# Second block's mixer: chunks of x, B, C and dt in reverse order, heads 8 to 15 first, some work moved from VectorE to ScalarE

## The chip, the cores and the metric

The kernel runs on one core of one Trainium2 chip. The metric is the time of one execution on the device in microseconds; a kernel is told by the median of its runs.

## What is computed

Four layers run one after the other on a sequence of 256 rows of width 1024: two of a first block, two of a second. Each layer is a mixer and a gated feed-forward. The change touches the mixer of the second block alone, so it runs twice in an execution:

```python
def hybrid_mixer(h, w_in, conv_w, conv_b, dt_bias, a_log, d_skip, ssm_norm, w_out, cos, sin):
    bsz, s, _ = h.shape
    proj = h @ w_in
    q, k, v, z, xbc, dt = jnp.split(proj, [Q_END, K_END, V_END, Z_END, XBC_END], axis=-1)
    ...
    attn = dilated_attention(q, k, v).reshape(bsz, s, ATTN_WIDTH).astype(h.dtype)
    xbc = jax.nn.silu(causal_depthwise_conv(xbc, conv_w, conv_b))
    xs, bm, cm = jnp.split(xbc, [SSM_INNER, SSM_INNER + SSM_GROUPS * D_STATE], axis=-1)
    ...
    dt = jax.nn.softplus(dt.astype(jnp.float32) + dt_bias.astype(jnp.float32))
    a_neg = -jnp.exp(a_log.astype(jnp.float32))
    y = ssd_chunked(xs, dt, a_neg, bm, cm) + d_skip.astype(jnp.float32)[:, None] * xs.astype(jnp.float32)
    y = y.reshape(bsz, s, SSM_INNER).astype(h.dtype) * jax.nn.silu(z)
    gsize = SSM_INNER // SSM_GROUPS
    y = rmsnorm(y.reshape(bsz, s, SSM_GROUPS, gsize), ssm_norm.reshape(SSM_GROUPS, gsize))
    y = y.reshape(bsz, s, SSM_INNER)
    return jnp.concatenate([attn, y], axis=-1) @ w_out
```

`ssd_chunked` is the state space part with 16 heads in two groups of 8. Per head, the weights exp(cs_l − cs_s) times the product C·B, below the diagonal, times dt times x give y, where cs is the running sum of dt·a. With 256 rows this is three blocks of 128 by 128 per head: two on the diagonal and one below.

## The kernel before, in words

Every weight matrix comes from memory in slots of two (or four) tiles of 128 rows; six slots form a ring (`RING`, L25). Each slot is split in two halves that TensorE can multiply in one pass each: ScalarE writes the high half w_hi (L927), VectorE the low half w_lo (L1273), and TensorE makes three sweeps over the slot (L519, L522, L525). All other products and the transposes go to four PSUM banks `misc`, in turn, so an item can only start when the reader of the item four places earlier is done (`bank_of`, L596).

All engines run lists that are written out by hand. TensorE's is the string `order` in `plan_b` (L171): names with a number like xd0 or z1 are slots of the weights, all others are small items. The ones that matter here: S and PT and O are the scores, transposed weights and outputs of the attention; xT0 to xT5 are the transposes of the 12 tiles of x, B and C (two tiles each) ahead of the convolution; xsT the transposes back; cb the products C·B; cs the running sums of dt·a; cr0 to cr7 the sums spread over a block, for a pair of heads; y0 to y7 the outputs for a pair; ssT the transposes of the result for w_out. ScalarE and VectorE work down their lists in `body_b` (L1135 and L1564), and ahead of an item they split all slots up to five past it (`split_until`, `LOOK`, L273). So a small instruction on ScalarE often has a w_hi ahead of it, and one on VectorE a w_lo, which waits for that w_hi.

The projection for x, B, C and dt is four chunks of 388 columns, xd0 to xd3, in that order; dt stands in the last 16 columns, so its softplus (L1191 to L1194 on ScalarE, L1620 to L1632 on VectorE) comes late, behind the attention. `channels` copies a transposed pair of tiles from PSUM (L1156), `convolve` applies the four taps on VectorE: two instructions for the last tap and the bias (L1587), six for the others (L1592). `conv_silu` follows on ScalarE (L1161). The x part is transposed back, copied (L1200) and scaled by dt on VectorE (L1642), and multiplied by D on GpSimd (L1852). For each pair of heads VectorE subtracts and clips the exponents of the two diagonal blocks (four instructions, L1673), ScalarE takes exponentials (two of the block below with a bias, L1222; two over both heads' diagonal blocks, L1226), VectorE multiplies by the masked C·B (L1702), TensorE forms y (L788 to L791), VectorE adds x·D (L1661). The exponents of a pair live in one of three buffers.

## Time and profile before

| | |
|---|---|
| median of 3 runs | 1524.75 us (1524.16 to 1525.41) |
| the profiled execution | 1523.84 us, its span 1522.0 us |
| TensorE busy | 1466.7 us, 96% of the span |
| VectorE busy | 954.1 us, 63% |
| ScalarE busy | 784.2 us, 52% |
| GpSimd busy | 89.0 us, 6% |
| TensorE's granted clock over the run | 0.995 |
| chain of work that ended last | TensorE 81%, VectorE 12%, ScalarE 4% |

Busy time is the share in which an engine has an instruction in work; for TensorE, whose instructions overlap, their ends are modelled. The mixers of the second block lie at about 817 to 985 us and 1166 to 1334 us of the span and show the same times in both layers. Times in rows are from the start of the span.

### The profile page before, as it was taken

To read this page: it belongs to the slowest core of one execution; us is meant where nothing else is said; L and a number is where in the kernel's file an instruction comes from. 1 tells how busy PE (TensorE), PEld (TensorE's weight loads), DVE (VectorE), ACT (ScalarE), POOL (GpSimd) and SP (SyncE) were. 2 spreads that over 40 slices of the span, in tenths; PEclk is the share of its full clock that TensorE was granted. 3 is DMA by queue.
4 is the path that set the end of the run, shared out by engine and by line. 5 is a ranking of instruction groups with operands and counts; after the bars stand their busy time and mean duration, and the time that the engine had idled before them with its cause. 6 is when DMAs were issued, how large, how long until landed. Compare 5 with 4: busy or idle time off the path is not lost.

```text
span 1522.0 us, 19420 instructions
## 1 busy us (share of the span) xinstructions
PE 1466.7 (96%) x7525; PEld 1252.1 (82%) x7525; DVE 954.1 (63%) x1352; ACT 784.2 (52%) x1226; POOL 89.0 (6%) x94
## 2 busy tenths in 40 slices
PE   4989999999999899999999999999999998999997
PEld 4878888888888788888888988888888987888886
DVE  5586776555466787555555697755555588755554
ACT  4666445444367544554444675644445575554442
POOL 0031200000002120000000010000000001000000
PEclk9999999999999999999999999999999999999999
DMA  7743365666465434566654343466554343455651
GB/s 220 228 141 111 97 182 179 205 187 188 141 198 168 124 125 138 164 196 209 188 186 133 115 142 110 142 205 202 187 186 146 111 140 112 152 190 185 190 187 50
DMA packets 180332, 245.86 MB, mean 162 GB/s; under 512 B 21008, under 2 KB 131984, under 8 KB 180240
## 3 DMA queue, kind: packets, MB, share of 16 engines
q1 hardware_dynamic: 180240, 244.61, 51.4%
q8 instruction: 60, 0.98, 0.3%
q14 instruction: 32, 0.26, 0.0%
HBM read 243.52 MB, written 1.05 MB: 161 GB/s over the span
## 4 chain that ended last, share of the span: by engine, by line
PE 81%; DVE 12%; ACT 4%; issue 1%; SPq 1%; DMA 1%; POOL 0%; POOLq 0%; ACTq 0%; DVEq 0%
PE acc L525 14%; PE acc L519 14%; PE acc L522 14%; PE misc L519 10%; PE misc L525 10%; PE misc L522 10%; DVE w_lo L1273 4%; DVE arena L1592 2%; PE misc L613 2%; PE misc L708 2%; PE misc L837 1%; ACT w_hi L927 1%; ACT arena L990 1%; PE misc L779 1%; PE misc L623 1%
## 5 line engine op out<-in xcount | busy, mean ns | idle before, releaser
L1273 DVE TENSOR_TENSOR w_lo<-w_raw,w_hi 128x1024 fp32r<-128x1024 f32 (+3 forms) x472 | 561.3, 1200 | 342.2 <-ACT w_hi L927 340.6
L927 ACT ACTIVATE w_hi<-w_raw 128x1024 fp32r<-128x1024 f32 (+3 forms) x472 | 480.2, 1028 | 297.6 <-PE misc L525 164.1
L519 PE MATMUL acc<-w_hi,h_hi 128*128 128x512 f32 (+3 forms) x832 | 208.8, 374 | 10.1 <-ACT h_hi L962 10.1
L525 PE MATMUL acc<-w_hi,h_lo 128*128 128x512 f32 (+3 forms) x832 | 201.4, 365 | 1.4 <-DVE arena L1568 1.4
L522 PE MATMUL acc<-w_lo,h_hi 128*128 128x512 f32 (+3 forms) x832 | 201.2, 364 | 0.0
L519 PE MATMUL misc<-w_hi,h_hi 128*128 128x512 f32 x640 | 175.5, 396 | 0.0
L522 PE MATMUL misc<-w_lo,h_hi 128*128 128x512 f32 x640 | 171.5, 390 | 0.0
L525 PE MATMUL misc<-w_hi,h_lo 128*128 128x512 f32 x640 | 171.5, 390 | 0.0
L519 PEld LDWEIGHTS acc<-w_hi,h_hi 128*128 128x128 f32 x832 | 143.0, 189 | 32.3 <-ACT h_hi L962 10.5
L525 PEld LDWEIGHTS acc<-w_hi,h_lo 128*128 128x128 f32 x832 | 148.4, 189 | 23.2 <-DVE arena L1568 1.7
L522 PEld LDWEIGHTS acc<-w_lo,h_hi 128*128 128x128 f32 x832 | 148.5, 189 | 21.9
L525 PEld LDWEIGHTS misc<-w_hi,h_lo 128*128 128x128 f32 x640 | 120.2, 188 | 25.8
L522 PEld LDWEIGHTS misc<-w_lo,h_hi 128*128 128x128 f32 x640 | 120.1, 188 | 25.7
L519 PEld LDWEIGHTS misc<-w_hi,h_hi 128*128 128x128 f32 x640 | 117.2, 188 | 22.3
L519 PE MATMUL acc<-w_hi,st_hi 128*128 128x512 f32 (+1 forms) x456 | 124.8, 390 | 0.0
L525 PE MATMUL acc<-w_hi,st_lo 128*128 128x512 f32 (+1 forms) x456 | 123.1, 387 | 0.0
L522 PE MATMUL acc<-w_lo,st_hi 128*128 128x512 f32 (+1 forms) x456 | 123.1, 387 | 0.0
L522 PEld LDWEIGHTS acc<-w_lo,st_hi 128*128 128x128 f32 x456 | 85.4, 188 | 17.0
L525 PEld LDWEIGHTS acc<-w_hi,st_lo 128*128 128x128 f32 x456 | 85.4, 188 | 17.0
L519 PEld LDWEIGHTS acc<-w_hi,st_hi 128*128 128x128 f32 x456 | 84.2, 188 | 15.6
L613 PE MATMUL misc<-const,arena 128*128 128x128 f32 (+1 forms) x444 | 62.2, 284 | 13.0 <-DVE arena L1490 10.7
L1018 ACT ACTIVATE st_hi<-misc 128x512 fp32r<-128x512 f32 x44 | 26.3, 599 | 91.8 <-PE misc L837 91.8
(194 smaller groups left out, 1261.3 us busy)
## 6 DMA issues: line engine op xcount, KB each, us to landing
w_raw<-in_w_in SPq DMA_DIRECT2D x92, 512.0 KB, 3.7
w_raw<-in_w_gate SPq DMA_DIRECT2D x176, 256.0 KB, 2.9
w_raw<-in_w_up SPq DMA_DIRECT2D x176, 256.0 KB, 3.1
w_raw<-in_w_down SPq DMA_DIRECT2D x88, 512.0 KB, 3.5
w_raw<-in_w_out SPq DMA_DIRECT2D x40, 512.0 KB, 3.5
w_raw<-in_w_in SPq DMA_DIRECT2D x32, 388.0 KB, 3.1
w_raw<-in_w_in SPq DMA_DIRECT2D x16, 336.0 KB, 3.4
w_raw<-in_w_proj_a SPq DMA_DIRECT2D x8, 512.0 KB, 4.3
```

The source lines that it names most:

```text
L519: pe.matmul(dst, st[0][:, k, t * P:(t + 1) * P], rhs, start=first, stop=False)
L522: pe.matmul(dst, st[0][:, k, t * P:(t + 1) * P], rhs, start=False, stop=False)
L525: return pe.matmul(dst, st[1][:, k, t * P:(t + 1) * P], rhs, start=False, stop=last)
L613: tr = pe.transpose(b[0:n, i * P:(i + 1) * P], src, ident)
L623: mm = pe.matmul(b[:, i * keys:(i + 1) * keys], qk[0:d, hd, nq * P:(nq + 1) * P], qk[0:d, HB + hd // group, 0:keys], start=True, stop=True)
L708: mm = pe.matmul(b[:, n * P:(n + 1) * P], keys, queries, start=True, stop=True)
L779: mm = pe.matmul(b[:, n * P:(n + 1) * P], bc(a, [P, P]), tri, start=True, stop=True)
L837: tr = pe.transpose(misc[0][:, at:at + P], f_act[:, t, kk * P:(kk + 1) * P], ident)
L927: act.activation(w_hi[:, g % RING, 0:w], w_raw[:, g % RING, 0:w], ACT.Copy)\
L1018: act.activation(st_hi[:, at:at + 2, :].rearrange("p k t -> p (k t)"), misc[0][:, :], ACT.Copy)\
L1273: dve.tensor_tensor(w_lo[:, g % RING, 0:w], w_raw[:, g % RING, 0:w], w_hi[:, g % RING, 0:w].bitcast(F32), ALU.subtract)\
L1592: dve.scalar_tensor_tensor(out=cv[:, k, :], in0=xc[:, k, tap:tap + T], scalar=conv[:, 12 * tap + k:12 * tap + k + 1], in1=cv[:, k, :], op0 ...
```

## The change

The chunks are computed as xd3, xd2, xd1, xd0, z1, z0; the pairs of heads run 4, 5, 6, 7, 0, 1, 2, 3 (`PAIRS`); the sums (ssT2, ssT3) of the second group come before those of the first, and w_out's slots are taken in that order. Softplus moves up into the attention, ahead of the copy of PT4. A scaling of x by dt is left out: log(dt) is added to the exponents instead, as a bias of ScalarE's exponentials, of which there are now four per pair for the diagonal blocks. VectorE's four instructions per pair for the exponents become one minimum of PSUM with cs. The last tap and the bias of the convolution move to ScalarE, which applies them straight from PSUM. The product with D moves from GpSimd into VectorE's sum for y, two instructions for a pair instead of one. The exponentials of pairs 4, 5 and 6 stand ahead of the copy of xd0 and of all SiLUs.

```diff
--- before.py
+++ after.py
     order = """
-        nT0 nT1 qkv0 nT2 nT3 qkv0 qkv1 qkv1 cvT0 cvT1 qkv2 qkv2 xd0 xd0 qkT0 qkT1 qkT2 qkT3 qkT4 xd0 S0 S1 xd0
-        xd1 PT0 S2 xd1 xT0 O0 PT1 S3 xd1 O1 PT2 S4 xd1 xd2 O2 PT3 S5 xd2 xT1 O3 PT4 xd2 xT2 O4 PT5 xd2 O5
-        xd3 attT0 attT1 xd3 xT3 xd3 xd3 z0 xT4 xT5 z0 z0 xsT0 xsT1 xsT2 xsT3 z0 z1 cb0 cb1 cs cr0 cr1
-        z1 y0 cr2 z1 y1 cr3 z1 y2 cr4 wo0 y3 cr5 wo0 y4 cr6 wo1 y5 cr7 ssT0 ssT1 wo1 y6 y7 wo0 wo0 wo1
-        ssT2 ssT3 wo1 wo0 wo0 wo1 mT0 mT1 wo1 mT2 mT3"""
+        nT0 nT1 qkv0 nT2 nT3 qkv0 qkv1 qkv1 cvT0 cvT1 qkv2 qkv2 xd3 xd3 qkT0 qkT1 qkT2 qkT3 qkT4 xd3 S0 S1 xd3
+        xd2 PT0 S2 xd2 xT5 O0 PT1 S3 xd2 O1 PT2 S4 xd2 xd1 O2 PT3 S5 xd1 xT4 O3 PT4 xd1 O4 PT5 xd1 O5
+        xd0 attT0 attT1 cs xd0 xT3 xT2 cr4 xd0 cr5 cr6 xd0 z1 xT1 xT0 z1 z1 cb0 cb1 xsT1 xsT3 z1 y4 cr7
+        z0 y5 cr0 xsT0 xsT2 z0 y6 cr1 z0 y7 cr2 z0 wo0 y0 cr3 wo0 y1 ssT2 ssT3 wo1 y2 wo1 y3
+        wo0 wo0 wo1 ssT0 ssT1 wo1 wo0 wo0 wo1 mT0 mT1 wo1 mT2 mT3"""
 ...
+PAIRS = (4, 5, 6, 7, 0, 1, 2, 3)
 ...
                     b = wait_bank(layer, f"xT{i}")
                     act.activation(xc[:, 2 * i:2 * i + 2, TAPS - 1:], b[:, :].rearrange("p (k t) -> p k t", k=2),
-                                   ACT.Copy).then_inc(*AC.mark(f"xT{i}"))
+                                   ACT.Copy).then_inc(*AC.mark())
+                    if i == 5:
+                        act.wait_ge(*DV_.at(layer, "cvT1"))
+                    for k in (2 * i, 2 * i + 1):
+                        act.activation(cv[:, k, :], b[:, (k % 2) * T:(k % 2 + 1) * T], ACT.Identity,
+                                       scale=conv[:, 36 + k:37 + k], bias=conv[:, 48 + k:49 + k])\
+                            .then_inc(*AC.mark(f"xT{i}"))
 
                 def conv_silu(g):
-                    act.wait_ge(*DV_.at(layer, f"conv{2 * g + 1}"))
+                    act.wait_ge(*DV_.at(layer, f"conv{2 * g}"))
                     act.activation(cv[:, 4 * g:4 * g + 4, :], cv[:, 4 * g:4 * g + 4, :], ACT.Silu)\
                         .then_inc(*AC.mark(f"conv_silu{g}"))
 ...
+                def decays(hp):
+
+                    j = PAIRS.index(hp)
                     b = wait_bank(layer, f"cr{hp}")
                     act.wait_ge(*DV_.at(layer, f"cr{hp}"))
-                    E = Ex[hp % 3]
+                    E = Ex[j % 3]
                     for u in range(2):
+                        hd = 2 * hp + u
                         act.activation(E[:, u, P:2 * P], b[:, (2 * u + 1) * P:(2 * u + 2) * P], ACT.Exp,
-                                       bias=ncx[:, 2 * hp + u:2 * hp + u + 1]).then_inc(*AC.mark(f"cr{hp}"))
-                    both = E.rearrange("p u (b t) -> p u b t", b=3)
-                    for c in (0, 2):
-                        act.activation(both[:, :, c, :], both[:, :, c, :], ACT.Exp).then_inc(*AC.mark(f"ex{hp}"))
-                    if hp == 5:
-                        split_until(layer, ORD[1].before["misc", "cr6"] + LOOK)
-                        group_squares(0)
+                                       bias=ncx[:, hd:hd + 1]).then_inc(*AC.mark(f"cr{hp}"))
+                    for u in range(2):
+                        hd = 2 * hp + u
+                        for part, bias in ((0, dt_v[:, hd:hd + 1]), (2, dt_v[:, 16 + hd:17 + hd])):
+                            v = E[:, u, part * P:(part + 1) * P]
+                            act.activation(v, v, ACT.Exp, bias=bias).then_inc(*AC.mark(f"ex{hp}"))
+
+                softmax(layer, 0)
+                softmax(layer, 1)
+                mixed(3)
+                act.wait_ge(*DV_.at(layer, "pad"))
+                turned_weights(layer, 0)
+                softmax(layer, 2)
+                channels(5)
+                turned_weights(layer, 1)
+                softmax(layer, 3)
+                turned_weights(layer, 2)
+                softmax(layer, 4)
+                mixed(2)
+                turned_weights(layer, 3)
+                softmax(layer, 5)
+                act.wait_ge(*DV_.at(layer, "dt_u"))
+                act.activation(dt_v, dt_v, ACT.Exp).then_inc(*AC.mark())
+                act.activation(ea, prm[:, 16:32], ACT.Exp).then_inc(*AC.mark())
+                act.wait_ge(*AC.now(layer))
+                act.activation(dt_v, dt_v, ACT.Ln, bias=1.0).then_inc(*AC.mark("dt_ln"))
+                channels(4)
+                turned_weights(layer, 4)
+                turned_weights(layer, 5)
+                mixed(1)
+                operand(layer, "attT0")
+                operand(layer, "attT1")
+                act.wait_ge(*DV_.at(layer, "dt"))
+                act.activation(dt_v, dt_m, ACT.Ln).then_inc(*AC.mark("log_dt"))
+                channels(3)
+                channels(2)
+                decays(4)
+                decays(5)
+                decays(6)
+                mixed(0)
+                conv_silu(2)
+                channels(1)
+                channels(0)
+                conv_silu(1)
+                turned_states(1)
+                turned_states(3)
+                conv_silu(0)
+                copy_product(layer, "z1", lambda t: zs[:, t, 512:1024], ACT.Silu, "x")
+                decays(7)
+                decays(0)
+                turned_states(0)
+                turned_states(2)
+                decays(1)
+                split_until(layer, ORD[1].before["misc", "cr2"] + LOOK)
+                group_squares(1)
+                decays(2)
+                copy_product(layer, "z0", lambda t: zs[:, t, 0:512], rms="x")
+                decays(3)
 ...
+                def exponents(hp):
+
+                    j = PAIRS.index(hp)
+                    b = wait_bank(layer, f"cr{hp}")
+                    if j >= 3:
+                        dve.wait_ge(*PE.at(layer, f"y{PAIRS[j - 3]}"))
+                    diagonal = Ex[j % 3].rearrange("p u (b t) -> p u b t", b=3)[:, :, 0:3:2, :]
+                    own = cs[:, 0:32].rearrange("p (t h a) -> p h t a", t=NT, a=1)[:, 2 * hp:2 * hp + 2, :, :]
+                    dve.tensor_tensor(diagonal, b[:, :].rearrange("p (u t q) -> p u t q", u=2, t=NT),
+                                      bc(own, [P, 2, NT, P]), ALU.min).then_inc(*DV_.mark(f"cr{hp}"))
 ...
+                convolve(4)
+                weighed(layer, 4)
+                weighed(layer, 5)
+                operand(layer, "attT0")
+                operand(layer, "attT1")
+                b = wait_bank(layer, "cs")
+                dve.tensor_copy(cs, b[:, 0:48]).then_inc(*DV_.mark("cs"))
+                dve.wait_ge(*AC.at(layer, "log_dt"))
+                dve.wait_ge(*DV_.now(layer))
+                dve.tensor_tensor(dt_v, dt_v, cs[:, 0:32], ALU.subtract).then_inc(*DV_.mark())
+                dve.wait_ge(*DV_.now(layer))
+                dve.tensor_tensor(ncx, dt_v[:, 0:16], cs[:, 32:48], ALU.add).then_inc(*DV_.mark())
+                exponents(4)
+                convolve(3)
+                exponents(5)
+                exponents(6)
+                convolve(2)
+                convolve(1)
                 for g in range(2):
                     b = wait_bank(layer, f"cb{g}")
                     dve.tensor_tensor(cbm[:, g, 0:P], b[:, 0:P], tri, ALU.mult).then_inc(*DV_.mark())
                     dve.tensor_copy(cbm[:, g, P:2 * P], b[:, P:2 * P]).then_inc(*DV_.mark())
                     dve.tensor_tensor(cbm[:, g, 2 * P:3 * P], b[:, 2 * P:3 * P], tri, ALU.mult)\
 ...
                 def head_pair_out(hp):
 
                     b = wait_bank(layer, f"y{hp}")
-                    cols = slice(2 * hp * SP, (2 * hp + 2) * SP)
-                    dve.tensor_tensor(ys[:, :, cols], b[:, 0:T].rearrange("p (t c) -> p t c", t=NT), xs[:, :, cols],
-                                      ALU.add).then_inc(*DV_.mark(f"y{hp}"))
 ...
                     for u in range(2):
                         hd = 2 * hp + u
+                        cols = slice(hd * SP, (hd + 1) * SP)
+                        src = b[:, 0:T].rearrange("p (t c) -> p t c", t=NT)[:, :, u * SP:(u + 1) * SP]
+                        dve.scalar_tensor_tensor(out=ys[:, :, cols], in0=xs[:, :, cols],
+                                                 scalar=prm[:, 32 + hd:33 + hd], in1=src, op0=ALU.mult, op1=ALU.add)\
+                            .then_inc(*DV_.mark(f"y{hp}"))
+
+                def weighted_decays(hp):
+
+                    E = Ex[PAIRS.index(hp) % 3]
+                    dve.wait_ge(*AC.at(layer, f"ex{hp}"))
+                    dve.wait_ge(*DV_.at(layer, f"cb{hp // 4}"))
+                    g = cbm[:, hp // 4, :].rearrange("p (a k) -> p a k", a=1)
+                    dve.tensor_tensor(E, E, bc(g, [P, 2, 384]), ALU.mult).then_inc(*DV_.mark(f"M{hp}"))
 
 ...
+                weighted_decays(4)
+                convolve(0)
+                weighted_decays(5)
+                weighted_decays(6)
+                exponents(7)
+                head_pair_out(4)
+                weighted_decays(7)
                 exponents(0)
+                head_pair_out(5)
+                weighted_decays(0)
+                exponents(1)
+                head_pair_out(6)
+                weighted_decays(1)
+                head_pair_out(7)
+                times_silu(1)
+                exponents(2)
+                weighted_decays(2)
+                normalised(1)
+                exponents(3)
+                head_pair_out(0)
+                weighted_decays(3)
+                head_pair_out(1)
+                operand(layer, "ssT2")
+                operand(layer, "ssT3")
+                head_pair_out(2)
+                head_pair_out(3)
+                times_silu(0)
+                normalised(0)
 ...
-                pool.wait_ge(*par_at(layer))
-                for i in range(4):
-                    t, half = i // 2, i % 2
-                    pool.wait_ge(*AC.at(layer, f"xs{i}"))
-                    v = xs[:, t, 512 * half:512 * half + 512].rearrange("p (h d) -> p h d", h=8)
-                    dsk = prm[:, 32 + 8 * half:40 + 8 * half].rearrange("p (h a) -> p h a", a=1)
-                    pool.tensor_tensor(v, v, bc(dsk, [P, 8, SP]), ALU.mult).then_inc(*PO.mark("xsd"))
-                for g in range(2):
 ...
```

Three places show how the instructions stand now. The first is ScalarE in the attention of the second block, from the split ahead of softmax 5 to the copy of PT4 (`w_hi` is a split, L990 or L992 an exponential of the softmax, L1156 or L1158 the copy of a pair of transposed tiles, L998 or L1000 the copy of a PT):

```order
L927 ACTIVATE w_hi<-w_raw 128x776
L998 ACTIVATE arena<-misc 128x512
L990 ACTIVATE arena,small<-arena,small 128x256 x2
L927 ACTIVATE w_hi<-w_raw 128x776
L1156 ACTIVATE arena<-misc 128x2x256
L998 ACTIVATE arena<-misc 128x512
```

That is the kernel before; the same stretch in the changed kernel reads:

```order
L929 ACTIVATE w_hi<-w_raw 128x776
L1000 ACTIVATE arena<-misc 128x512
L992 ACTIVATE arena,small<-arena,small 128x256 x2
L1218 ACTIVATE ssm<-ssm 128x32
L1219 ACTIVATE ssm<-ssm 128x16
L1221 ACT_TABLE_LOAD
L1221 ACTIVATE ssm<-ssm 128x32
L929 ACTIVATE w_hi<-w_raw 128x776
L1158 ACTIVATE arena<-misc 128x2x256
L1163 ACTIVATE arena<-misc,conv 128x256 x2
L1000 ACTIVATE arena<-misc 128x512
```

Softplus with a table load (L1218 to L1221) and the two instructions for the last tap and the bias (L1163) now stand between softmax 5 and the copy of PT4.

The second place is ScalarE between the copies of xT2 and the copy of the last chunk of x (L1041, 128x388), in the changed kernel. L1195 and L1201 are the exponentials of a pair of heads.

```order
L1158 ACTIVATE arena<-misc 128x2x256
L1163 ACTIVATE arena<-misc,conv 128x256 x2
L1195 ACT_TABLE_LOAD
L1195 ACTIVATE arena<-misc,ssm 128x128 x2
L1201 ACTIVATE arena<-arena,ssm 128x128 x4
L929 ACTIVATE w_hi<-w_raw 128x1024
L1195 ACTIVATE arena<-misc,ssm 128x128 x2
L1201 ACTIVATE arena<-arena,ssm 128x128 x4
L1195 ACTIVATE arena<-misc,ssm 128x128 x2
L1201 ACTIVATE arena<-arena,ssm 128x128 x4
L929 ACTIVATE w_hi<-w_raw 128x1024
L1041 ACTIVATE arena<-acc,small 128x388 x2
```

In the kernel before, the copy of a chunk stood there without exponentials ahead of it; these came after all SiLUs.

The third place is TensorE in the changed kernel from cr4 (L779, first row, right behind the transposes xT3 and xT2) to the transposes xT1 and xT0 (L615, last row); three rows of sweeps are a slot.

```order
L779 MATMUL misc<-const,ssm 128x128 x4
L520 MATMUL acc<-w_hi,h_hi 128x388 x4
L523 MATMUL acc<-w_lo,h_hi 128x388 x4
L526 MATMUL acc<-w_hi,h_lo 128x388 x4
L779 MATMUL misc<-const,ssm 128x128 x8
L520 MATMUL acc<-w_hi,h_hi 128x388 x4
L523 MATMUL acc<-w_lo,h_hi 128x388 x4
L526 MATMUL acc<-w_hi,h_lo 128x388 x4
L520 MATMUL acc<-w_hi,h_hi 128x512 x4
L523 MATMUL acc<-w_lo,h_hi 128x512 x4
L526 MATMUL acc<-w_hi,h_lo 128x512 x4
L615 MATMUL misc<-const,arena 128x128 x8
```

Between the two groups of transposes stand the cr of three pairs and three slots; before, xT2 ran earlier, ahead of O4, and all cr came after the SiLUs.

## Rows read from the trace of the kernel before

**Rows 1.** Waits, TensorE, whole span: us in total, times, longest
```profile
PE misc L788 <- DVE arena L1702: 3.3, 2, 1.7
PE misc L765 <- DVE arena L1642: 3.0, 2, 1.5
PE misc L779 <- DVE arena L1650: 2.9, 2, 1.5
...
PE misc L613 <- ACT arena L1161: 2.2, 4, 0.8
```

**Rows 2.** Timeline, TensorE, around y0: start, duration, instructions [idle before]
```profile
918.54 1.07 PE L525 MATMUL acc<-w_hi,h_lo 128*128 128x512 f32 x4
921.25 0.43 PE L788 MATMUL misc<-arena 128*128 128x64 f32 x2 [1.65 <-DVE arena L1702]
```

**Rows 3.** Timeline, ScalarE and then TensorE, from softmax 5 to O4
```profile
874.29 0.51 ACT L990 ACTIVATE arena<-arena,small 128x256 f32<-128x256 f32 x1 [2.47 <-DVE small L1339]
...
876.51 0.58 ACT L998 ACTIVATE arena<-misc 128x512 f32<-128x512 f32 x1
...
877.14 1.10 PE L638 MATMUL misc<-arena 128*128 128x64 f32 x8 [0.18 <-ACT arena L998]
```

**Rows 4.** Timeline, ScalarE, softplus of dt
```profile
897.38 0.23 ACT L1191 ACTIVATE ssm<-ssm 128x32 f32<-128x32 f32 x1 [1.28 <-DVE ssm L1625]
...
897.73 1.28 ACT L1194 ACT_TABLE_LOAD   x1
899.02 0.23 ACT L1194 ACTIVATE ssm<-ssm 128x32 f32<-128x32 f32 x1
```

**Rows 5.** Groups by shape, ScalarE, 821 to 962 us: count | busy us, mean ns
```profile
L927 ACT ACTIVATE w_hi<-w_raw 128x1024 fp32r<-128x1024 f32 x20 | 20.9, 1054 | 1.0 <-PE acc L525 1.0
...
L998 ACT ACTIVATE arena<-misc 128x512 f32<-128x512 f32 x6 | 3.5, 585 | 0.4 <-PE misc L613 0.4
...
L990 ACT ACTIVATE arena<-arena,small 128x128 f32<-128x128 f32 x8 | 3.1, 389 | 2.1 <-DVE small L1339 2.1
...
L1039 ACT ACTIVATE arena<-acc,small 128x256 f32<-128x256 f32 x6 | 2.5, 472 | 4.1 <-PE acc L525 4.1
L1039 ACT ACTIVATE arena<-acc,small 128x512 f32<-128x512 f32 x4 | 2.5, 681 | 0.0
```

**Rows 6.** Timeline, TensorE, a slot of 388, one of 512, eight transposes
```profile
889.51 0.87 PE L519 MATMUL acc<-w_hi,h_hi 128*128 128x388 f32 x4
...
891.64 1.08 PE L519 MATMUL acc<-w_hi,h_hi 128*128 128x512 f32 x4
...
894.38 1.03 PE L613 MATMUL misc<-const,arena 128*128 128x128 f32 x8
895.16 1.17 PE L519 MATMUL acc<-w_hi,h_hi 128*128 128x512 f32 x4
```

**Rows 7.** Timeline, TensorE, an output y and the decays of a pair
```profile
926.35 0.33 PE L788 MATMUL misc<-arena 128*128 128x64 f32 x2
...
927.63 1.11 PE L779 MATMUL misc<-const,ssm 128*128 128x128 f32 x8
928.50 1.17 PE L519 MATMUL acc<-w_hi,h_hi 128*128 128x512 f32 x4
```

**Rows 8.** Groups by shape, VectorE, 821 to 962 us
```profile
L1273 DVE TENSOR_TENSOR w_lo<-w_raw,w_hi 128x1024 fp32r<-128x1024 f32 x21 | 26.9, 1298 | 4.7 <-ACT w_hi L927 4.7
L1592 DVE SCALAR_TENSOR_TENSOR arena<-arena,conv 128x256 f32<-128x256 f32 x36 | 16.7, 505 | 0.6
...
L1702 DVE TENSOR_TENSOR arena<-arena 128x768 f32<-128x768 f32 x8 | 7.6, 951 | 1.8 <-ACT arena L1226 1.8
L1587 DVE TENSOR_SCALAR arena<-arena,conv 128x256 f32<-128x256 f32 x12 | 4.4, 407 | 0.0
L1326 DVE TENSOR_TENSOR arena<-misc,const 128x512 f32<-128x512 f32 x6 | 4.1, 684 | 0.7 <-PE misc L623 0.7
...
L1648 DVE TENSOR_TENSOR arena<-misc,const 128x128 f32<-128x128 f32 x2 | 0.6, 276 | 0.0
```

More of the change, by code:

```diff
@@ L165, in plan_b @@
         add(f"wo{i}", "w_out_2", 1536, 512 * i, 512, 2, 12, "mix", 0)
+        ch[f"wo{i}"].slots = [(k, 2) for k in (0, 2, 8, 10, 4, 6)]
     def whole(n):
@@ L258 @@
     {"attT0": ("st", 0, 2, 1.0), "attT1": ("st", 2, 2, 1.0),
-     **{f"ssT{i}": ("h", 2 * i, 2, 1.0) for i in range(4)}},
+     **{f"ssT{i}": ("h", (2 * i + 4) % KD, 2, 1.0) for i in range(4)}},
 )
@@ L577, in sweep @@
                         pe.wait_ge(*DV_.at(layer, f"nT{n}"))
-                    for dst, st, tile, t, k, hi, lo in cells:
-                        mm = low(dst, st, tile, t, hi, k == c.ktiles - 1)
+                    for dst, st, tile, t, first, last, hi, lo in cells:
+                        mm = low(dst, st, tile, t, hi, last)
                     return mm
@@ L782, in shared_b @@
                     pe.wait_ge(*DV_.at(layer, f"M{i}"))
+                    if i in (0, 4):
+                        pe.wait_ge(*AC.at(layer, f"xs{2 + i // 4}"))
                     b = bank_of(layer, name)
@@ L1201, in body_b @@
                         .then_inc(*AC.mark(f"xs{i}"))
-                conv_silu(2)
-                copy_product(layer, "z0", lambda t: zs[:, t, 0:512], ACT.Silu, "x")
                 def group_squares(g):
@@ L1230, in body_b @@
+                operand(layer, "ssT2")
+                operand(layer, "ssT3")
+                split_until(layer, ORD[1].before["misc", "y3"] + LOOK)
+                act.wait_ge(*AC.at(layer, "z0.t1"))
+                for t in range(NT):
+                    act.activation(zs[:, t, 0:512], zs[:, t, 0:512], ACT.Silu).then_inc(*AC.mark("z0_silu"))
+                group_squares(0)
                 operand(layer, "ssT0")
                 operand(layer, "ssT1")
-                split_until(layer, ORD[1].before["misc", f"y{SH // 2 - 1}"] + LOOK)
@@ L1233, in body_b @@
-                act.wait_ge(*AC.at(layer, "z1.t1"))
-                for t in range(NT):
-                    act.activation(zs[:, t, 512:1024], zs[:, t, 512:1024], ACT.Silu).then_inc(*AC.mark("z1_silu"))
-                group_squares(1)
-                operand(layer, "ssT2")
-                operand(layer, "ssT3")
                 for i in range(4):
@@ L1585, in convolve @@
                     dve.wait_ge(*AC.at(layer, f"xT{i}"))
-                    for k in (2 * i, 2 * i + 1):
-                        dve.tensor_scalar(cv[:, k, :], xc[:, k, 3:3 + T], conv[:, 36 + k:37 + k],
-                                          conv[:, 48 + k:49 + k], ALU.mult, ALU.add).then_inc(*DV_.mark())
                     for tap in range(3):
-                        dve.wait_ge(*DV_.now(layer))
+                        if tap:
+                            dve.wait_ge(*DV_.now(layer))
                         for k in (2 * i, 2 * i + 1):
@@ L1625, in body_b @@
                 dve.tensor_tensor(dt_v, dt_u, dt_a, ALU.min).then_inc(*DV_.mark("dt_u"))
-                convolve(4)
+                row_max(layer, 2)
+                weighed(layer, 0)
+                row_max(layer, 3)
+                convolve(5)
+                weighed(layer, 1)
+                row_max(layer, 4)
+                weighed(layer, 2)
+                row_max(layer, 5)
+                weighed(layer, 3)
                 dve.wait_ge(*AC.at(layer, "dt_ln"))
-                dve.tensor_tensor(dt_m, dt_m, dt_v, ALU.add).then_inc(*DV_.mark("dt"))
+                dve.scalar_tensor_tensor(out=dt_m, in0=dt_u, scalar=1e-37, in1=dt_v, op0=ALU.max, op1=ALU.add)\
+                    .then_inc(*DV_.mark("dt"))
                 dve.wait_ge(*DV_.now(layer))
```

134 lines of the change are left out of this document (21 added, 113 removed).

## The prediction

> **What bounds the kernel now.** The table of the profile shows TensorE busy for 96% of the span, so I asked first what it waits for. The list of its waits over the whole span [rows 1] puts four of the larger ones into the second block's mixer, each twice, once per layer: the transposes of the convolved x behind a SiLU (1.1 us per layer), the first C·B product behind VectorE's scaling of x by dt (1.5), the second pair of decays behind VectorE's masks (1.45), the first output y0 behind the weighted decays (1.65). That is 11.4 us in all, 5.7 per layer. The reader is to see that three of the four are ended by VectorE. The timeline at y0 [rows 2] shows that a listed wait is a little short of what it costs: the last sweep of the slot begins at 918.54 and takes 0.91 us to the next start (as between the sweeps of a slot elsewhere), so TensorE could have begun at 919.45, began at 921.25, and lost 1.80 us where 1.65 are listed. With 0.15 us for each of the five pieces (the SiLU's wait is two pieces) a layer loses 6.45 us there. Between these places TensorE's starts follow each other without a gap, so the layer's time is TensorE's work plus its waits, and the change leaves TensorE's work as it is. The question is only which waits go and which come.
>
> **What goes.** The first product, the second decays and y0 are now behind other work, and x is no longer scaled by dt, so I take all 6.45 us per layer as gone and look for the new ones, in the order in which TensorE meets them. ScalarE starts its next instruction 0.1 us before the last one ends (a pair of 0.472 us shows 0.84 us of busy time, 2.5 us for three pairs [rows 5]); I cost its instructions at their duration less that 0.1.
>
> **New wait 1, O4.** In the kernel before, softmax 5 starts at 874.29, when VectorE's row maximum is there, the copy of PT4 ends at 877.09, and O4 starts at 877.14, already 0.18 late [rows 3]. Three things move. VectorE's convolution ahead of that row maximum loses two instructions of 0.37 us (4.4 us over 12 [rows 8]): 0.75 us earlier. Between softmax 5 and the copy ScalarE now runs softplus of dt: from its first Exp to the end of Ln it is 897.38 to 899.25, with a table load of 1.28 inside [rows 4]: 1.87 later. And the block of channels ahead of the copy gets two instructions that apply the last tap and the bias. No row has such an instruction; one with one per-partition operand on the same shape takes 0.472, and a per-partition operand adds 0.096 (0.681 against 0.585 on 128x512 [rows 5]), so 0.57, less overlap 0.47, two of them 0.94 later. O4 starts 2.06 us later, and the xT2 transposes (0.39, half of the 0.78 of eight [rows 6]) that ran before O4 are still to come: **2.45 us** of TensorE's time. What softplus cost at its old place, ahead of the SiLU of x, is part of the 1.1 us that I count as gone.
>
> **New wait 2, xT1.** The xT1 transposes need the copy of the last x chunk, which ScalarE now makes behind three blocks of exponentials. From the start of the xT3 transposes both sides can be added up. TensorE: xT3 and xT2 0.78, cr4 0.87 [rows 7], a slot 2.13 to 2.2, cr5 and cr6 1.75, a slot 2.2, the first z slot 2.74 [rows 6]: 10.6 us. ScalarE and VectorE: the first four transposes and the hand-over 0.6; two blocks of channels, each a copy of 0.49 and two times 0.47, 2.86; table load 1.28; six exponentials of 0.29 (0.389 with overlap [rows 5]) 1.75; the split w_hi 1.05; then VectorE, which had to wait for exactly this split because its own split w_lo stands ahead of the next exponents, w_lo 1.2 and one minimum of 0.68 [rows 8]; two blocks of exponentials 3.5; one more w_hi 0.95; the two copies of 388 columns 1.05 (between 0.47 and 0.68 each, with overlap). That is 14.9 us: TensorE waits **4.3 us**.
>
> **New wait 3, y4.** From that copy on: Silu table 1.28, SiLU of B and C 0.95 (the size of a w_hi of 1024), w_hi 0.95, two blocks of channels 2.86, a SiLU 0.95, a w_hi 0.95, 7.95 us; then VectorE two w_lo 2.4, six masks of 0.18, 1.1, and the weighting M4 0.95 [rows 8], 12.4 in all. TensorE: xT1 and xT0 0.78, two slots 5.55, the products and two groups of transposes 2.2 (the products about as long as a y, 1.28), a slot 2.8: 11.4. Wait **1.0 us**.
>
> **New waits 4 and 5, xsT2 and y6.** From y4 on VectorE does a convolution (2.7, 16.7 us over six), two weightings 1.8, a w_lo and the minimum for cr7, 6.55 us. ScalarE can only then load the Exp table (the load stands behind the wait for VectorE), 1.28, and read the bank with two exponentials, 0.6: 8.45. TensorE wants that bank for xsT2 after y4 1.28, cr7 0.87, a slot 2.8, y5 1.28, cr0 0.87 and xsT0 0.4, 7.6 with the hand-overs: **0.85 us**. y6 wants the bank of y5, which VectorE reads after M7 (four exponentials later, 9.6, plus 0.95), a w_lo, a minimum and the sums: 12.7; TensorE is there at 8.45 + 0.4 + 2.8: **1.0 us**. From y7 on each output is prepared three pairs ahead, and I find no wait up to the last slot.
>
> **What costs nothing.** VectorE and GpSimd lose work (the scaling by dt, the products with D, the first taps, four of five instructions per pair of decays). Nothing is subtracted for it beyond the 6.45: VectorE's work now ends ahead of the new waits or idles for ScalarE's splits. If TensorE's waits were shorter than I think, this relief would be what is left, and rival B holds it. The slots of w_out in another order move the same bytes.
>
> **Sum.** 2.45 + 4.3 + 1.0 + 0.85 + 1.0 = 9.6 us of new waits against 6.45 of old ones, 3.15 per layer, 6.3 for the two. The profiled execution took 1523.84 us, so 1530.1. The median of the runs shown is 0.9 us above that execution; I leave it out of the sum and in the range. Bounds of the two new instructions: if the second operand were free (0.37 each), O4 loses 0.2, xT1 0.4 and y4 0.4, 1.0 per layer, 1528.1. If neither the new instructions nor the exponentials overlapped (0.57 and 0.39), 18 exponentials ahead of xT1, ten ahead of y6 and the ten new instructions add about 3.4 per layer, 1536.9. I take the middle because the row of 0.472 shows the overlap on the nearest shape.
>
> A measurement of this kernel tells about 0.2%, 3 us, from no change; the forecast lies just beyond.
>
> **Rivals.** *A, faster.* VectorE is the bound, as three of the four old waits say, and ScalarE takes the added work into its idle time. It decides if the 14.9 us ahead of xT1 fall below TensorE's 10.6; then waits 3 to 5 fall as well, since all hang on the same ScalarE queue, and only O4 stays: 2.45 − 6.45 = −4.0 per layer, 1515.8. Against it: every term of the 14.9 has a row, and 4.3 us of it would have to be wrong. 0.09. *B, no change.* xT1 waits as I say, but y4, xsT2 and y6 do not, because VectorE's relief takes it ahead at each small step; I place them to a microsecond at best. 6.75 − 6.45 = 0.3 per layer, 1524.4, and up to 1527.8 with one of them back. 0.20. *C, much slower.* A switch of ScalarE's table costs the path more than its load. There are six per layer instead of five, and four stand on the waits above (Ln, Exp, Silu, Exp). If each cost a second load's time, it would be 4 × 1.28 = 5.1 more per layer, 1540.3. Against it: the Ln starts 0.01 us after its load ends, and the load begins 0.12 us after the end of the first Exp, with a short second one between [rows 4]. 0.03. The Trainium skill, "ScalarE: Activation LUTs", section "What ACT_TABLE_LOAD costs", states about 1.28 us for the load and about 1.38 us more for a drain; by that page the sum would be an estimated 5.5 us per layer higher, 1541, but the row of this case shows the load's part alone. That the change does not do what it says is excluded by the order of the instructions; it shows the new places of softplus, exponentials and copy.
>
> **How the numbers follow.** Forecast 0.68, with its own range 1526 to 1535; A 0.09, B 0.20, C 0.03. The range 1523 to 1536 takes in most of B and the upper bound, and leaves out A, C and the tails. Slower by over 0.2%: 0.70 (the forecast without its lowest part, C); within 0.2%: 0.21; faster: 0.09.
>
> **What would show it.** In the list of TensorE's waits, O's matmuls behind ScalarE's copy with 2.6 to 2.9 us per layer, the transposes behind ScalarE's copy of the last x chunk with about 4, y behind the weighting or the sum with 1 to 2, and the old waits for masks and scaling gone. ScalarE's exponentials on 128x128 at 0.39 and its instructions with two operands at 0.57 would show the two prices right. If the xT1 transposes do not wait, the main step is wrong.

## The result, and the profile after

| | median | range |
|---|---|---|
| changed kernel, 5 runs | 1533.51 us | 1532.72 to 1534.69 |
| kernel before beside it, 5 runs | 1524.16 us | 1523.27 to 1525.41 |

The ratio is 1.0059, 95% interval 1.0048 to 1.007: the change costs 9 us. The profiled execution took 1533.51 us (span 1531.7) against 1523.84 before. VectorE's busy time fell from 954.1 to 932.9 us, ScalarE's rose from 784.2 to 806.0.

TensorE's waits in the mixer, whole span (us in total, times, longest), to be set against [rows 1]:

```profile
PE misc L615 <- ACT arena L1041: 8.5, 2, 4.2
PE misc L640 <- ACT arena L1000: 5.8, 2, 2.9
PE misc L790 <- DVE arena L1689: 2.1, 2, 1.1
...
PE misc L615 <- ACT arena L1195: 0.5, 1, 0.5
```

All four old waits are gone, and three new ones stand twice each: xT1 behind the copy of the last x chunk (4.2), O4 behind the copy of PT4 (2.9), y6 behind the sums of y5 (1.1). No y4 behind its weighting is listed, and the wait at xsT2 came in one layer only, 0.5 us long.

ScalarE from softmax 5 to the copy of PT4, for [rows 3, 4], and its instructions by shape, 822 to 965 us (count, busy us, mean ns), for [rows 5]:

```profile
875.64 0.21 ACT L1218 ACTIVATE ssm<-ssm 128x32 f32<-128x32 f32 x1
875.76 0.20 ACT L1219 ACTIVATE ssm<-ssm 128x16 f32<-128x16 f32 x1
875.98 1.28 ACT L1221 ACT_TABLE_LOAD   x1
877.27 0.23 ACT L1221 ACTIVATE ssm<-ssm 128x32 f32<-128x32 f32 x1
...
878.62 1.01 ACT L1163 ACTIVATE arena<-misc,conv 128x256 f32<-128x256 f32 x2
879.52 0.60 ACT L1000 ACTIVATE arena<-misc 128x512 f32<-128x512 f32 x1
```

```profile
L1201 ACT ACTIVATE arena<-arena,ssm 128x128 f32<-128x128 f32 x32 | 10.2, 396 | 0.0
L1163 ACT ACTIVATE arena<-misc,conv 128x256 f32<-128x256 f32 x12 | 6.1, 568 | 0.0
```

The two prices set for the new instructions, the tap with its bias and the exponential with one, came out at 0.568 and 0.396 us, against 0.57 and 0.389. What the list of waits can't show is in TensorE's timeline (start, duration, instructions) behind O4 and behind xT1:

```profile
880.18 1.10 PE L640 MATMUL misc<-arena 128*128 128x64 f32 x8 [2.92 <-ACT arena L1000]
881.12 0.93 PE L615 MATMUL misc<-const,arena 128*128 128x128 f32 x4
881.70 1.64 PE L520 MATMUL acc<-w_hi,h_hi 128*128 128x388 f32 x4
883.14 1.50 PE L523 MATMUL acc<-w_lo,h_hi 128*128 128x388 f32 x4
...
906.85 1.97 PE L615 MATMUL misc<-const,arena 128*128 128x128 f32 x8 [4.24 <-ACT arena L1041]
908.47 2.06 PE L520 MATMUL acc<-w_hi,h_hi 128*128 128x512 f32 x4
910.33 1.85 PE L523 MATMUL acc<-w_lo,h_hi 128*128 128x512 f32 x4
912.01 1.08 PE L526 MATMUL acc<-w_hi,h_lo 128*128 128x512 f32 x4
```

A sweep of 388 columns takes 0.87 in [rows 6], one of 512 takes 1.08, eight transposes 1.03; here they take nearly twice that. The two stretches by windows (PE busy, weight loads, VectorE, ScalarE, GpSimd, then the granted clock):

```profile
881.70:885.30 3.60, 3.60 (x15) 3.60 (x14) 3.30 (x7) 1.54 (x2) 0.00 (x0) 0.59 0.33 88
906.85:913.00 6.15, 6.15 (x21) 5.23 (x22) 2.91 (x6) 6.14 (x10) 0.00 (x0) 0.58 0.34 102
```

The granted clock is 0.59 and 0.58 there, so most of each stretch ran at the lower level, 1.2 GHz; before each, TensorE had stood idle for 2.9 and 4.2 us. Counted from the first 388-column slot of a mixer to the same slot of the next layer (836.86 to 1185.91 before, 837.98 to 1192.09 after), the first layer became 5.06 us longer. The second, to the last matmul of the kernel, became 3.50 longer. The 1.12 us ahead of the first mixer are scatter: its start lay between 835.67 and 838.86 in the profiles of this study, which all share that code.

### The profile page after: what moved, and what is told of

Its sections match the earlier page's. It is cut to its first block, busy times and chain, and to the rows that moved or that the text cites. A ratio compares the mean times of both kernels' runs of the same rounds, so it can differ in the third digit from the quotient of the medians.

```text
span 1531.7 us, 19424 instructions
## 1 busy us (share of the span) xinstructions
PE 1471.7 (96%) x7525; PEld 1257.9 (82%) x7525; DVE 932.9 (61%) x1288; ACT 806.0 (53%) x1286; POOL 76.7 (5%) x86
## 4 chain that ended last, share of the span: by engine, by line
PE 86%; DVE 6%; ACT 4%; issue 2%; SPq 1%; DMA 1%; POOL 0%; POOLq 0%; ACTq 0%; DVEq 0%
PE acc L520 16%; PE acc L526 15%; PE acc L523 15%; PE misc L520 10%; PE misc L526 10%; PE misc L523 10%; PE misc L615 3%; DVE w_lo L1297 2%; PE misc L710 2%; PE misc L625 1%; PE misc L839 1%; PE misc L640 1%; ACT w_hi L929 1%; PE misc L662 1%; ACT arena L1201 1%
## 5 line engine op out<-in xcount | busy, mean ns | idle before, releaser
L520 PE MATMUL acc<-w_hi,h_hi 128*128 128x512 f32 (+3 forms) x832 | 212.0, 378 | 9.7 <-ACT h_hi L964 9.7
L615 PE MATMUL misc<-const,arena 128*128 128x128 f32 (+1 forms) x444 | 64.2, 290 | 19.9 <-DVE arena L1514 10.7
L615 PEld LDWEIGHTS misc<-const,arena 128*128 128x128 f32 (+1 forms) x444 | 54.9, 148 | 25.9 <-DVE arena L1514 11.5
```

Source lines behind the costliest of these rows:

```text
L520: pe.matmul(dst, st[0][:, k, t * P:(t + 1) * P], rhs, start=first, stop=False)
L615: tr = pe.transpose(b[0:n, i * P:(i + 1) * P], src, ident)
```

## The experiments

The theory after the first look: TensorE's waits at O4 and xT1 come from ScalarE's order, and the clock falls behind them, which costs on top. Rivals are given with each run. Ratios are to the kernel before, run beside each on the same chip.

| run | us | ratio, 95% interval |
|---|---|---|
| busy_o4 | 1531.54 | 1.0048, 1.0034 to 1.0061 |
| busy_xt1 | 1534.80 | 1.0066, 1.0053 to 1.0078 |
| xd0_early | 1531.22 | 1.0041, 1.0029 to 1.0054 |
| softplus_late | 1527.99 | 1.0023, 1.0013 to 1.0034 |
| both | 1524.66 | 0.9990, 0.9981 to 0.9999 |
| m4_early | 1534.88 | 1.0052, 1.0040 to 1.0065 |
| slots_moved | 1528.40 | 1.0015, 1.0006 to 1.0023 |
| taps_on_act | 1520.40 | 0.9967, 0.9955 to 0.9980 |
| taps_on_dve | 1533.28 | 1.0059, 1.0045 to 1.0073 |
| both_taps_dve | 1524.32 | 1.0002, 0.9993 to 1.0010 |
| exp_preload | 1518.10 | 0.9960, 0.9948 to 0.9973 |
| exp_behind_split | 1515.98 | 0.9943, 0.9929 to 0.9956 |

The kernel before had medians of 1524.34 us beside the first four, 1526.0 beside the next four, then 1524.37 for three and 1524.43. So medians of runs from different chips compare only to about 2 us; the ratios hold more closely.

### Is the low clock a cost of its own? (busy_o4, busy_xt1)

```diff
+                b = bank_of(layer, f"O{g}")
+                if block == 1 and g == 4:
+                    for _n in range(28):
+                        pe.transpose(b[:, 0:P], ident, ident)
                 pe.wait_ge(*AC.at(layer, f"PT{g}"))
```

> TensorE runs 28 more transposes of the identity into O4's own bank while it waits for the copy of PT4. Theory (the granted clock of 0.59 behind the wait comes from the idle time, and O4 lies on the path): O4 starts no later, the slot behind it runs at the full clock, 2.2 us in place of 3.55, and the whole stage behind it comes 1.35 us earlier per layer: 2.7 us less than the changed kernel, about 1530.8. Rival (something else, such as late splits or other traffic, slows the slot): the slot still takes 3.5 us and the time stays at 1533.5 or rises.

busy_xt1 does the same ahead of xT1 (the line that asks for O's bank has moved up here too, without transposes):

```diff
                 elif kind == "xT":
+                    if i == 1:
+                        b = bank_of(layer, name)
+                        for _n in range(42):
+                            pe.transpose(b[:, 0:P], ident, ident)
```

> The same with 42 transposes ahead of xT1, in the 4.2 us of the wait for the last chunk of x. Theory (ScalarE and VectorE set when M4 and the sums of y5 are there, so the 2.5 us that TensorE loses to the low clock behind xT1 only take the place of waits): transposes and slot at the full clock, 0.78 and 2.8 us, but a wait of 1.2 to 1.4 us at y4 and one of up to 1 at xsT2 or more at y6 appear, and the time stays within 1 us of 1533.5. Rival (the low clock costs in full): no new wait, 2.5 us less per layer, 1528.5. Second rival (the clock has another cause): the slot still takes 4.5 us.

TensorE's timeline of busy_o4:

```profile
876.61 3.22 PE L636 MATMUL misc<-const 128*128 128x128 f32 x28
879.70 1.10 PE L643 MATMUL misc<-arena 128*128 128x64 f32 x8
880.64 0.61 PE L615 MATMUL misc<-const,arena 128*128 128x128 f32 x4
881.00 0.95 PE L520 MATMUL acc<-w_hi,h_hi 128*128 128x388 f32 x4
```

O4 starts as late as before, 42.2 us behind the mixer's first slot, but the sweep behind it takes 0.95: idleness had brought the clock down. In the first layer that saves 1.57 us. In the second, nothing: the changed kernel's own second layer had the same wait of 2.92 and no low clock behind it. So 2.0 us came in place of 2.7. And busy_xt1:

```profile
902.27 4.75 PE L758 MATMUL misc<-const 128*128 128x128 f32 x42
906.86 1.04 PE L615 MATMUL misc<-const,arena 128*128 128x128 f32 x8
907.65 1.17 PE L520 MATMUL acc<-w_hi,h_hi 128*128 128x512 f32 x4
...
919.34 0.43 PE L794 MATMUL misc<-arena 128*128 128x64 f32 x2 [1.01 <-DVE arena L1703]
...
927.96 0.63 PE L615 MATMUL misc<-const,arena 128*128 128x128 f32 x4 [0.67 <-ACT arena L1199]
...
932.44 0.41 PE L794 MATMUL misc<-arena 128*128 128x64 f32 x2 [1.10 <-DVE arena L1693]
```

At the full clock the two waits that had been missing are there, y4 (1.01) and xsT2 (0.67), and y6 starts 94.7 us behind the first slot of the mixer, as in the changed kernel's first layer (94.6). The clock behind xT1 had only taken the place of waits. The median is 1.3 us above the changed kernel's, though, a little more than expected: in the second layer the low clock behind O4 came this time (its first sweeps take 1.21 and 1.50 us).

### Which part of the order costs? (xd0_early, softplus_late, both)

```diff
                 decays(4)
+                mixed(0)
                 decays(5)
                 decays(6)
-                mixed(0)
```

> ScalarE copies the last chunk of x behind the first pair's exponentials, not behind the third's. Theory (the chain of ScalarE and VectorE from xT3 to y6 is what takes longer than TensorE's work): xT1 no longer waits and nothing behind it runs slow, but the chain gets shorter only by the order of its splits, some 1 to 2 us, and the rest comes back as waits of 2 to 3 us at the transposes of x behind their SiLU and at y4 and y6: 2 to 4 us less in all, 1529.5 to 1531.5. Rival (the wait at xT1 is itself the price): it and the slow stretch go, 6.7 us per layer, 1520.

The wait at xT1 is gone, and TensorE's list shows what came instead:

```profile
PE misc L640 <- ACT arena L1000: 5.9, 2, 2.9
PE misc L790 <- DVE arena L1699: 3.5, 2, 1.8
PE misc L615 <- ACT arena L1169: 3.5, 2, 1.8
```

Of 8.5 us of waits 7.0 came back at y4 and at the transposes behind the SiLU. What is too long is the chain from xT3 to y6, which alternates between ScalarE and VectorE.

softplus_late moves the lines of softplus on ScalarE, and VectorE's two instructions for dt behind `weighed(layer, 5)`:

```diff
                 softmax(layer, 5)
-                act.wait_ge(*DV_.at(layer, "dt_u"))
-                act.activation(dt_v, dt_v, ACT.Exp).then_inc(*AC.mark())
...
                 channels(4)
                 turned_weights(layer, 4)
                 turned_weights(layer, 5)
+                act.wait_ge(*DV_.at(layer, "dt_u"))
+                act.activation(dt_v, dt_v, ACT.Exp).then_inc(*AC.mark())
...
                 mixed(1)
```

> Softplus of dt, with its table load, stands behind the copy of PT5, not ahead of PT4's, and VectorE's two instructions on dt move with it. Theory: O4's wait falls by 1.8 us, to about 1.1, the slot behind it runs at the full clock, and as the stage behind O4 hangs on TensorE's start all of it is gained: 3.1 us per layer, 6.2 in all, 1527.3. Rival (the clock stays low behind any wait): 1.8 per layer, 1529.9. Second rival (the later softplus delays the copy of the chunk behind it, or cs): no gain, 1533.5.

O4 waits 1.15 us, no low clock follows (1.00), and xT3 starts 50.8 us behind the first slot, where the changed kernel had 53.9: by the medians 5.5 us less than the change. In the profile the first layer gained the expected 3.2, the second 1.6, as the changed kernel's second layer had lost no clock at O4. This is the dearer of the two moves, though its wait is the shorter, as the whole stage behind O4 hangs on TensorE's start.

> Both moves together: softplus behind the copy of PT5, and the last chunk of x copied behind the first pair's exponentials. Theory (two separate places: TensorE's start into the mixer, and the chain of ScalarE and VectorE behind xT3): the gains add up, 5.5 and 2.3 us as measured, 1525.7, with O4's wait at about 1.1, none at xT1, and 1.7 to 1.8 us each at the transposes of x and at y4. Rival (both gains are the same lost clock, counted twice): about 1528, no better than softplus alone.

As expected, O4 waits 1.2 us, xT1 not at all, and the transposes behind the SiLU and y4 wait 1.8 each. The gains add up: from first slot to first slot and from there to the last matmul, the two layers are 4.3 and 3.4 us shorter than the change's, 7.6 where 7.8 were expected. The mended order stands level with the kernel before: 0.9990 by the ratio, while its two layers are 0.9 us longer than those of the profile before.

### Can the chain be shortened? (m4_early, slots_moved)

```diff
                 conv_silu(2)
+                conv_silu(1)
                 channels(1)
                 channels(0)
-                conv_silu(1)
...
                 weighted_decays(4)
+                convolve(1)
+                split_until(layer, ORD[1].before["misc", "cb1"] + LOOK)
                 weighted_decays(5)
+                convolve(0)
                 weighted_decays(6)
                 exponents(7)
                 head_pair_out(4)
+                head_pair_out(5)
                 weighted_decays(7)
                 exponents(0)
-                head_pair_out(5)
```

`convolve(1)` stood ahead of the masks, `convolve(0)` behind the first weighting, and the masks made the splits that are now written out. slots_moved has all this and, on ScalarE, `turned_states(2)` behind `decays(1)`:

```diff
-cb0 cb1 xsT1 xsT3 z1 y4 cr7 z0 y5 cr0 xsT0 xsT2 z0 y6 cr1 z0 y7 cr2
+cb0 cb1 xsT1 z1 xsT3 cr7 y4 z0 y5 cr0 z0 y6 xsT0 cr1 z0 y7 xsT2 cr2
```

> On top of both moves: VectorE masks the products and weights the first pair ahead of the convolution of x (chunks 2 and 3) and of the splits that wait for ScalarE, the SiLU of x's second half stands ahead of the copies of the last channels, and the sums of y5 stand ahead of the weighting of the fourth pair. Theory (waits at xsT and y4 come from VectorE's and ScalarE's order): the wait at y4 goes (1.8), the one at the transposes of x falls to about 1, and part comes back at xsT2, whose bank the exponentials of the fourth pair read late: 1 to 2 us less per layer than with both moves, 1522 to 1524. Rival (the chain through the last SiLU sets y7 however the first pair comes): no change against both moves, 1525.7.

> The same, and TensorE's order also changed: a slot of z between the two transposes of x behind the SiLU, the fourth pair's decays ahead of y4, and the other half's transposes one slot apart and later. Theory (the remaining waits are at places where TensorE has other work ready): waits between O4 and the last y under 1.5 us per layer, 3 to 4.5 us less per layer than with both moves, 1517 to 1520, under the kernel before. Rival (ScalarE's chain to the fourth pair decides): y7 waits what is saved ahead of it, 1522 to 1525.

Both failed, and by more than their rivals said: on the same chip m4_early is 10.2 us above `both` and slots_moved 3.7. In m4_early y4 starts 2.3 us earlier than with both moves, and then (ScalarE, TensorE):

```profile
920.15 1.06 ACT L1169 ACTIVATE arena<-arena 128x1024 f32<-128x1024 f32 x1 [7.86 <-DVE arena L1614]
...
924.68 1.08 PE L615 MATMUL misc<-const,arena 128*128 128x128 f32 x4 [4.50 <-DVE arena L1689]
```

ScalarE sits idle for 7.86 us ahead of its last SiLU, which needs the convolution that I had put later on VectorE. The split behind that SiLU holds back VectorE's w_lo, and behind w_lo stand the sums of y4, whose bank xsT0 wants. That is the rival's chain, but lengthened by the edit, where the rival had no change. In slots_moved it ends at y6 (2.07) and at cr1 (1.32 and 1.83).

### What is the relief of VectorE worth? (taps_on_act, taps_on_dve, both_taps_dve)

taps_on_act puts this one part of the change into the kernel before; the other two take it out of the changed kernel and of `both`.

```diff
+                    for k in (2 * i, 2 * i + 1):
+                        act.activation(cv[:, k, :], b[:, (k % 2) * T:(k % 2 + 1) * T], ACT.Identity,
+                                       scale=conv[:, 36 + k:37 + k], bias=conv[:, 48 + k:49 + k])\
+                            .then_inc(*AC.mark(f"xT{i}"))
...
-                    for k in (2 * i, 2 * i + 1):
-                        dve.tensor_scalar(cv[:, k, :], xc[:, k, 3:3 + T], conv[:, 36 + k:37 + k],
-                                          conv[:, 48 + k:49 + k], ALU.mult, ALU.add).then_inc(*DV_.mark())
```

> The kernel before with one part of the change alone: ScalarE computes the convolution's first product with the bias (two instructions of 0.47 per pair of tiles), and VectorE only the three other taps. Order and everything else as before. Theory (in the kernel before VectorE ends the waits behind the SiLUs, so its relief of 0.74 us per pair counts there): the old waits at the products and decays fall by up to 1.5 us per layer and O4 waits 0.2 longer: 1521 to 1523.5. Rival (ScalarE is the longer part of that chain as well): the copies come 0.2 later per pair, 1524.5 to 1527.

> The changed kernel with one part of it undone: VectorE computes the convolution's first product with the bias again, ScalarE only copies. Theory (in the new order ScalarE's chain sets O4, xT1 and all up to y6, so the work moved to ScalarE costs there what it gained in the old order): O4 waits 0.2 less, xT1 about 1.9 less, y6 1 to 2 us less per layer: 5.5 to 7.5 us above the kernel before instead of 9.4. Rival (VectorE ends these waits here too, as in the kernel before): VectorE's 4.4 us per layer come back as waits, 12 to 14 us above the kernel before.

> The same undoing on top of the two moves (softplus late, last chunk of x early), which stood at the kernel before less 1.3 us. Theory: the shorter ScalarE blocks bring xsT and y4 forward by 1 to 1.5 us per layer: 3 to 5 us under the kernel before, about what the first taps on ScalarE gave in the old order. Rival (VectorE's convolutions now end the chain to the last SiLU): the gain is eaten, at the kernel before or up to 2 us above.

In the old order the part is worth about 5 us (0.9967; 5.6 by the medians): the waits of cb and cr1 behind VectorE (1.5 each) are gone, O4 waits 0.5 longer and the transposes behind the SiLU 0.4. In the changed kernel it is worth nothing, 1.0059 with and without, and my expectation of 2 to 4 us from its removal was wrong. Of taps_on_dve:

```profile
PE misc L615 <- ACT arena L1041: 6.9, 2, 3.4
PE misc L640 <- ACT arena L1000: 4.8, 2, 2.4
PE misc L790 <- DVE arena L1685: 2.2, 2, 1.1
```

```profile
892.85 1.28 ACT L1189 ACT_TABLE_LOAD   x1 [1.01 <-DVE arena L1623]
...
920.11 1.06 ACT L1163 ACTIVATE arena<-arena 128x1024 f32<-128x1024 f32 x1 [3.72 <-DVE arena L1610]
```

both_taps_dve, at 1.0002, missed its 3 to 5 us as well: xT1 and the transposes no longer wait, and y4 waits 2.95 where it waited 1.8. ScalarE is done earlier with the channels in both, and then idles: in taps_on_dve 1.01 us for VectorE's minimum (none in the changed kernel) and 3.72 for its convolution (3.42 there), in both_taps_dve 7.84 for the convolution, where `both` has 5.39. I read this as one chain that crosses both engines: work moved from one to the other is still in it.

### A version that beats both (exp_preload, exp_behind_split)

With the taps on ScalarE the old order has one large wait left, y0 (1.64), and ahead of it a table load that starts only when VectorE is done (ScalarE in taps_on_act):

```profile
915.46 1.28 ACT L1228 ACT_TABLE_LOAD   x1 [4.11 <-DVE arena L1677]
```

One more exponential of `ea`, with the result that already stands there, brings the load forward:

```diff
+                split_until(layer, ORD[1].before["misc", "cr0"] + LOOK)
+                act.wait_ge(*DV_.at(layer, "dt_a"))
+                act.activation(ea, prm[:, 16:32], ACT.Exp).then_inc(*AC.mark())
                 for hp in range(SH // 2):
```

exp_preload lacks the first of these lines.

> The kernel before with the first taps on ScalarE (5 us under the kernel before), and one more exponential of 16 columns, whose result is the same as what stands there, issued on ScalarE as soon as its last SiLU and copy are done, in 4 us in which it idles: the Exp table is then there when the first decays come. Theory (the load of 1.28 us stands behind the wait for VectorE, so it lies on the path to y0, which waits 1.64): y0's wait falls by 1.3, 2.6 us less in all, 7 to 8 us under the kernel before. Rival (y1 and y2 wait for what follows in the same queue): no gain, 5 us under the kernel before.

> As the run before, but the early exponential stands behind the split w_hi that ScalarE makes there, not ahead of it. In the run before, y0's wait fell by 1.3 us as expected, and a wait of 1.33 at the second pair's decays came in its place: VectorE's masks stood behind a w_lo whose w_hi had become 1.5 us later. Theory: with the split first the masks are on time, neither wait is there, and y0 starts 1.2 to 1.3 us earlier per layer, 2.5 us less than the first taps alone gave: 7 to 8.5 us under the kernel before. Rival (the next exponentials or weightings set y1 and y2 anyway): 5 to 6 us under it, as the first taps alone.

exp_preload's timeline of TensorE:

```profile
913.17 1.16 PE L779 MATMUL misc<-const,ssm 128*128 128x128 f32 x8 [1.33 <-DVE arena L1656]
...
917.44 0.43 PE L788 MATMUL misc<-arena 128*128 128x64 f32 x2 [0.38 <-DVE arena L1708]
```

The wait had only moved ahead, to cr1; y0 starts 81.53 us behind the first slot, 81.58 without the extra exponential. By the ratios it is 0.07% faster than taps_on_act, within both intervals. In the profiles the first layers are equal, and the second is 1.6 us shorter, where taps_on_act had a low clock behind y0 and this run had none. Behind the split, in the last run, ScalarE and TensorE read:

```profile
908.41 1.08 ACT L927 ACTIVATE w_hi<-w_raw 128x1024 fp32r<-128x1024 f32 x1
909.51 1.28 ACT L1222 ACT_TABLE_LOAD   x1
910.80 0.22 ACT L1222 ACTIVATE ssm<-ssm 128x16 f32<-128x16 f32 x1
913.62 0.62 ACT L1231 ACTIVATE arena<-misc,ssm 128x128 f32<-128x128 f32 x2 [2.60 <-DVE arena L1680]
...
915.90 0.43 PE L788 MATMUL misc<-arena 128*128 128x64 f32 x2 [0.36 <-DVE arena L1709]
```

The exponentials now follow VectorE with no load between, the wait at cr1 is gone, and y0 starts 80.23 us behind the first slot: 1.35 us earlier per layer than without the extra exponential. 1515.98 us is 8.5 us below the kernel before and 17.5 below the changed one.

## Why the prediction was right, and where it was not

The direction and the mechanism were right, and one step was missing. Per layer, in us; a wait is its listed length and 0.15, O4 the later start (42.2 against 40.3 behind the first slot) and 0.39, the clock behind O4 the difference of the layers up to xT1, the clock behind xT1 the time from xT1 to y4 (13.77 and 12.98) less 11.32, which busy_xt1 takes without its wait:

| term | predicted | layer 1 | layer 2 |
|---|---|---|---|
| old waits gone | −6.45 | −6.45 | −6.45 |
| O4, with the transposes xT2 | 2.45 | 2.3 | 2.3 |
| low clock behind O4 | none | 1.55 | 0 |
| xT1 | 4.3 | 4.4 | 4.4 |
| low clock behind xT1 | none | 2.45 | 1.7 |
| y4 | 1.0 | 0 | 0 |
| xsT2 | 0.85 | 0 | 0.6 |
| y6 | 1.0 | 1.1 | 1.2 |
| sum | 3.15 | 5.35 | 3.75 |
| the layer, as measured | | 5.06 | 3.50 |

- **What goes**: all old waits went, as said.
- **New waits 1, 2 and 5** came at their places, for their releasers, within 0.2 us. The prices of the two new instructions held, and so did Ln 0.01 us behind its table load. Rival C fell by that row. The Trainium skill, "ScalarE: Activation LUTs", section "What ACT_TABLE_LOAD costs", adds a drain of about 1.38 us to the load's 1.28; this trace shows none around the load: in the changed kernel it starts at 875.98, 0.02 us behind the end of the exponential before it, and Ln starts 0.01 behind it. exp_behind_split took one load off the path, and y0 came 1.35 earlier, about the load alone; that load had stood behind 4.11 us of idle time, where a drain ahead of it would not have shown.
- **New waits 3 and 4** did not show as predicted. Their working was right, as busy_xt1 shows (1.01 at y4, 0.67 and 0.69 at xsT2): TensorE came late by what it had lost to the clock.
- **The missing step**: I priced a wait at its length. TensorE also ran its next slot at the lower clock behind O4 in the first layer (1.55), the part of the excess that busy_o4 took back, and behind xT1 in both (1.7 to 2.45). The second lost nothing beyond the waits it replaced but some tenths. The forecast of 1530.1 was 3.4 us short: 1.9 and 0.35 per layer are 2.3 of that, and 1.1 is the scatter ahead of the first mixer in the profiled execution.
- **"What costs nothing"** was half the story. The part of VectorE's relief that the taps make is worth about 5 us in the old order. I had put all of the 6.45 to the whole change, and so could not see that the rest of the change costs 9 us when the taps stay on VectorE (taps_on_dve, 1.0059) and about 14 when they are on ScalarE (1.0059 against 0.9967). That the order makes up this rest is not shown: three smaller parts are in it.

Rival A (faster) needed ScalarE's chain to fall under TensorE's 10.6 us ahead of xT1; it took 14.9 (891.92 to 906.85), as summed. Rival B is refuted by y6 and by the length of the stage: y4 and, in one layer, xsT2 did not wait, as it said, but by the clock and not by VectorE's relief. Its upper end of 1527.8 does not come out of its terms: one wait of 1.0 us back in both layers gives 1526.4.

Open: why the clock fell behind O4's wait of 2.92 in one layer and not in the other. Not tried alone: the new order itself, log(dt) as a bias, the single minimum per pair, the product with D on VectorE.

## What to carry to other kernels

Where two engines hand work back and forth, find the length of the whole chain between two fixed points of the bound engine; a wait removed inside it can come back behind it, as 7.0 of 8.5 us did in xd0_early. Test each part of a change in the old order as well: here one part alone gains about 5 us, while the rest of the change costs more than that. Before moving work to an idle engine, look at its table loads: here one could be brought into idle time behind the split, for an activation of 0.22 us, and y0 came 1.35 us earlier.

## What the runs showed of the hardware

The granted clock fell behind idle time of TensorE and stayed low for the work of about a slot. In the mixers of the second block it did so in all ten waits of 3.4 to 4.5 us (changed kernel, busy_o4, softplus_late, m4_early, taps_on_dve), in seven of eight of 2.9 to 3.0 us (changed kernel, busy_xt1, xd0_early, both_taps_dve), in all four of 2.1 to 2.4 us (slots_moved, taps_on_dve), and now and then behind shorter ones: 0.57 from 917 to 921 us in xd0_early, behind waits of 1.75 and 1.76 that 3.8 us of work lay between. Behind the six waits of 1.5 to 1.7 us in the kernel before it stayed at 1.00. Dummy transposes in the wait held it at 1.00 (busy_o4 from 876.6 to 884, busy_xt1 from 902.3 to 912).
